# Layer 0's input projection as three fp32r products of split tokens and weights

### What is the reference?

```python
for l in range(DEPTH):                       # DEPTH = 2
    h_x = ln_modulate(x, sh1x, sc1x)         # shift and scale come from silu(c) @ w_mod[l]
    h_c = ln_modulate(ctx, sh1c, sc1c)
    proj_x = h_x @ w_in[l]
    proj_c = h_c @ w_in[l]                   # last layer: only the key and value columns
    qn_x, qr_x = mla_queries(proj_x, g_q[l], w_uq[l], rope)
    kn_x, kr_x, v_x = mla_keys(proj_x[..., OFF_KV:OFF_F], g_kv[l], w_uk[l], w_uv[l], rope)
    attn_x = latent_attention(...)
    y_x = mixer_out(proj_x, attn_x, w_ao[l], w_fo[l], w_out[l])   # Fourier mix, gates, output projection
    x = ln_affine(ALPHA * x + gt1x * y_x, ln1_g[l], ln1_b[l])
    # then a dense SwiGLU (layer 0) or 8 experts, top 2 (layer 1), with a residual of its own
```

### Which lines change?

The four chunks of layer 0's `w_in` join the split chunks, and the modulated tokens are split into `i_hi` and `i_lo`, two channel blocks at a time. The projection calls `mm3`, with waits for the token parts in its first group. The matmul of 160 - 128 = 32 rotary columns now takes 96 columns, so that they land on the same partitions. ScalarE, VectorE and GpSimd get the splits in their orders. The helpers that are called, unchanged:

```diff
--- before.py
+++ after.py
@@ -447,6 +447,8 @@
         a_lo = over("a_lo", [P, 2, 4, SEQ], at_a + 4 * 2 * 4 * SEQ)
 
 
+        i_hi = over("i_hi", [P, KD, NTOK], at_q + 4 * 4096)
+        i_lo = over("i_lo", [P, KD, NTOK], at_a)
         g_hi = over("g_hi", [P, KD, NTOK], at_q)
         g_lo = over("g_lo", [P, KD, NTOK], at_ht)
         o_hi = [over("o_hi_v", [P, 4, NTOK], at_v), over("o_hi_r", [P, 3, NTOK], at_r),
@@ -641,6 +643,7 @@
         fhi_ok, flo_ok = sem("fhi_ok"), sem("flo_ok")
         m_done, mhi_ok, mlo_ok = sem("m_done"), sem("mhi_ok"), sem("mlo_ok")
         y_mm, y_read = sem("y_mm"), sem("y_read")
+        ihi_ok, ilo_ok = sem("ihi_ok"), sem("ilo_ok")
         fg_mm, fu_mm, fg_sig, fa_done = sem("fg_mm"), sem("fu_mm"), sem("fg_sig"), sem("fa_done")
         fd_mm = sem("fd_mm")
         r_mm, r_taken, route_ready = sem("r_mm"), sem("r_taken"), sem("route_ready")
@@ -679,7 +682,7 @@
             arrive.append(per_slot[n % SLOTS])
 
 
-        is_split = [name[0] in SPLIT for name, _ in chunks]
+        is_split = [name[0] in SPLIT or name[:2] == ("in", 0) for name, _ in chunks]
         splits_before = [sum(is_split[:n]) for n in range(n_static + 1)]
         n_split = splits_before[n_static]
         split_list = [n for n in range(n_static) if is_split[n]]
@@ -965,28 +968,22 @@
                         mm(psum[part0:part0 + m, i, :], v[:, k, c0:c0 + m], h_t[:, k, :], start=(k == 0), stop=last,
                            sig=in_mm if last else None, free=slot_free if last and i else None)
 
-            def input_projection(l):
-                pe.wait_ge(ht_act, tiles_before[2 * l + 1])
-                pe.wait_ge(ht_dve, tiles_before[2 * l + 1])
-
-                groups = [(0, 0, 0, 0), (0, P, 0, 0), (1, 0, 0, 1), (1, P, 64, 1),
-                          (2, 0, 0, 0), (2, P, 0, 0), (3, 0, 0, 0), (3, P, 0, 0)]
-                for i, (ch, c0, part0, full) in enumerate(groups):
-                    name = ("in", l, ch)
-                    shape = (KD, 160 if ch == 1 else 256)
-                    v = slot_view(arrived(name), 0, shape)
-                    m = ROPE if part0 else P
-                    a = 0 if full else q0[l]
-                    if i >= 4:
-                        if i - 4 < 3:
-                            pe.wait_ge(in_act, 3 * l + i - 3)
-                        else:
-                            pe.wait_ge(in_dve, 5 * l + 1)
+            def input_projection():
+                groups = [(0, 0, P), (0, P, P), (1, 0, P), (1, P - 64, 64 + ROPE),
+                          (2, 0, P), (2, P, P), (3, 0, P), (3, P, P)]
+                for i, (ch, c0, m) in enumerate(groups):
+                    v = split_chunk(("in", 0, ch), (KD, 160 if ch == 1 else 256))
+                    if 4 <= i < 7:
+                        pe.wait_ge(in_act, i - 3)
+                    elif i == 7:
+                        pe.wait_ge(in_dve, 1)
                     for k in range(KD):
+                        if i == 0 and k % 2 == 0:
+                            pe.wait_ge(ihi_ok, k // 2 + 1)
+                            pe.wait_ge(ilo_ok, k // 2 + 1)
                         last = k == KD - 1
-                        mm(psum[part0:part0 + m, i % 4, a:NTOK], v[:, k, c0:c0 + m], h_t[:, k, a:NTOK],
-                           start=(k == 0), stop=last, sig=in_mm if last else None,
-                           free=slot_free if last and i in (1, 3, 5, 7) else None)
+                        mm3(psum[0:m, i % 4, :], [x[:, k, c0:c0 + m] for x in v], (i_hi[:, k, :], i_lo[:, k, :]),
+                            start=(k == 0), stop=last, sig=in_mm if last else None, free=w_used if last and i % 2 else None)
 
             def query_norm(l):
                 a = q0[l]
@@ -1564,7 +1561,7 @@
                 mod_reduce((0, cb))
             for l in range(DEPTH):
                 if l == 0:
-                    input_projection(0)
+                    input_projection()
                     pe.wait_ge(in_act, 3)
                     query_norm(0)
                     key_norm(0)
@@ -1711,10 +1708,23 @@
             raw_first(3)
             act.wait_ge(raw_dve, TT)
             act.wait_ge(raw_act, TT)
+            def first_hi(j):
+
+                act.wait_ge(ht_act, j + 1)
+                act.wait_ge(ht_dve, j + 1)
+                act.activation(i_hi[:, 2 * j:2 * j + 2, :], h_t[:, 2 * j:2 * j + 2, :], ACT.Copy).then_inc(ihi_ok, 1)
+
             modulate_first(0)
+            first_hi(0)
+            first_hi(1)
             mod_copy((0, EARLY_MOD[2]))
             mod_copy((0, EARLY_MOD[3]))
+            split_hi(0)
             modulate_first(1)
+            first_hi(2)
+            first_hi(3)
+            split_hi(1)
+            split_hi(2)
 
             def latent(l, i, bank):
 
@@ -1744,6 +1754,8 @@
                     for i in range(3):
                         act.wait_ge(in_mm, i + 1)
                         latent(0, i, i)
+                        if i == 1:
+                            split_hi(3)
                     root(0, 0)
                     root(0, 1)
                     for n in range(2 * FG):
@@ -2198,10 +2210,22 @@
             mod_take((0, EARLY_MOD[1]))
             dve.wait_ge(raw_act, TT)
             dve.wait_ge(raw_dve, TT)
+            def first_lo(j):
+                dve.wait_ge(ihi_ok, j + 1)
+                low(i_lo[:, 2 * j:2 * j + 2, :], h_t[:, 2 * j:2 * j + 2, :], i_hi[:, 2 * j:2 * j + 2, :]).then_inc(ilo_ok, 1)
+
             modulate_first(0)
+            first_lo(0)
+            first_lo(1)
             mod_take((0, EARLY_MOD[2]))
             mod_take((0, EARLY_MOD[3]))
             modulate_first(1)
+            split_lo(0)
+            first_lo(2)
+            first_lo(3)
+            split_lo(1)
+            split_lo(2)
+            split_lo(3)
 
             for l in range(DEPTH):
                 a = q0[l]
@@ -2718,6 +2742,8 @@
                 pool.tensor_tensor(w_lo[:, n % SLOTS, a:size], ring[:, n % SLOTS, a:size],
                                    w_hi[:, q % HIS, a:size].bitcast(F32), ALU.subtract).then_inc(lo_pool, 1)
 
+            for q in range(4):
+                split_lo(q)
             for l in range(DEPTH):
                 a = q0[l]
                 pool.wait_ge(kr_sum, l + 1)
```

### What does the profiler show before the change?

One profiled execution on the slowest core, in us unless ns is written; L12 is line 12 of the kernel. 1 busy time (PEld: TensorE's weight loads), 2 busy tenths in 40 slices (PEclk: granted clock), 3 DMA queues, 4 the chain that ended last, 5 costly groups with the idle time before them and its releaser, 6 DMA issues.

```text
span 2308.2 us, 33336 instructions
## 1 busy us (share of the span) xinstructions
PE 2090.3 (91%) x13189; PEld 1440.2 (62%) x13189; DVE 970.8 (42%) x1450; ACT 751.1 (33%) x1007; POOL 603.1 (26%) x346
## 2 busy tenths in 40 slices
PE   6988889997999999988888589999999999998886
PEld 3454457776877778854576456666565666666654
DVE  2234432267222346744324644333443333445545
ACT  2034542234222234234433232223332223334442
POOL 0012222251112224112224013333222333233441
PEclk8999999999999999999899689999999999999997
DMA  7210115452254445411166068999978999989993
GB/s 273 96 42 19 37 37 166 171 173 92 92 181 167 144 139 190 144 41 37 54 220 237 24 266 340 401 400 417 387 274 338 395 402 421 385 323 410 419 421 148
DMA packets 158815, 514.85 MB, mean 223 GB/s; under 512 B 8492, under 2 KB 72108, under 8 KB 115524
## 3 DMA queue, kind: packets, MB, share of 16 engines
q1 hardware_dynamic: 158660, 512.69, 58.5%
HBM read 511.61 MB, written 1.05 MB: 222 GB/s over the span
## 4 chain that ended last, share of the span: by engine, by line
PE 71%; issue 9%; DVE 8%; POOL 5%; DMA 3%; ACT 3%; SPq 0%; DVEq 0%; POOLq 0%; ACTq 0%
PE psum L842 68%; POOL w_lo L2764 3%; POOL reg_p L2741 1%; DVE w_lo L2075 1%; PE psum L1126 1%; DMA ring<-in_w_mod 1%; DVE stat L2284 1%; ACT w_hi L1640 1%; DMA ring<-in_w_out 1%; DVE reg_q L2277 1%; DMA ring<-in_w_in 1%; ACT lat_q L1654 1%; DMA e_ring<-in_experts 0%; POOL w_lo L2718 0%; PE psum L1539 0%
## 5 line engine op out<-in xcount | busy, mean ns | idle before, releaser
L2764 POOL TENSOR_TENSOR w_lo<-e_ring,w_hi 128x512 fp32r<-128x512 f32 x92 | 217.7, 2368 | 530.4 <-PE psum L842 337.8
L2718 POOL TENSOR_TENSOR w_lo<-ring,w_hi 128x512 fp32r<-128x512 f32 (+1 forms) x88 | 202.2, 2299 | 561.9 <-ACT w_hi L1640 561.9
L842 PE MATMUL psum<-e_ring,reg_q 128*32 128x128 f32 (+3 forms) x4272 | 302.5, 332 | 11.6 <-issue 3.4
L2075 DVE TENSOR_TENSOR w_lo<-ring,w_hi 128x1536 fp32r<-128x1536 f32 (+1 forms) x88 | 161.4, 1839 | 338.2 <-ACT w_hi L1640 338.1
L1640 ACT ACTIVATE w_hi<-ring 128x2048 fp32r<-128x2048 f32 (+1 forms) x88 | 161.2, 1834 | 353.7 <-DMA ring<-in_w_in 84.4
L842 PEld LDWEIGHTS psum<-e_ring,reg_q 128*32 128x32 f32 (+1 forms) x4272 | 182.1, 120 | 117.0 <-issue 66.1
L2075 DVE TENSOR_TENSOR w_lo<-e_ring,w_hi 128x1536 fp32r<-128x1536 f32 x92 | 170.7, 1858 | 160.8 <-PE psum L842 135.0
L1979 ACT ACTIVATE w_hi<-e_ring 128x2048 fp32r<-128x2048 f32 x92 | 175.7, 1911 | 176.6 <-DMA e_ring<-in_experts 174.4
L842 PE MATMUL psum<-h_hi,w_hi 128*128 128x512 f32 (+1 forms) x400 | 149.6, 374 | 11.4 <-issue 11.4
L842 PE MATMUL psum<-reg_q 96*128 96x512 f32 (+4 forms) x300 | 130.2, 561 | 19.1 <-ACT reg_v L1805 10.1
L842 PE MATMUL psum<-h_lo,w_hi 128*128 128x512 f32 (+1 forms) x400 | 147.3, 368 | 0.0
(11 more groups left out here) (306 smaller groups left out, 3761.9 us busy)
## 6 DMA issues: line engine op xcount, KB each, us to landing
e_ring<-in_experts SPq DMA_DIRECT2D x240, 1024.0 KB, 9.6
e_more<-in_experts SPq DMA_DIRECT2D x96, 1024.0 KB, 9.7
ring<-in_w_mod SPq DMA_DIRECT2D x48, 1024.0 KB, 7.8
ring<-in_w_in SPq DMA_DIRECT2D x22, 1024.0 KB, 5.3
ring<-in_w_ff_down SPq DMA_DIRECT2D x22, 1024.0 KB, 5.0
ring<-in_w_out SPq DMA_DIRECT2D x12, 1024.0 KB, 5.0
ring<-in_w_ff_gate SPq DMA_DIRECT2D x11, 1024.0 KB, 5.3
ring<-in_w_ff_up SPq DMA_DIRECT2D x11, 1024.0 KB, 5.4
```

The source lines that it names most:

```text
L842: ins = pe.matmul(o, lhs, rhs, start=start, stop=stop, **kw)
L2075: return dve.tensor_tensor(dst, src, hi.bitcast(F32), ALU.subtract)
L2718: pool.tensor_tensor(w_lo[:, n % SLOTS, a:size], ring[:, n % SLOTS, a:size], w_hi[:, q % HIS, a:size].bitcast(F32), ALU.subtract).then_inc ...
L2764: pool.tensor_tensor(lo_slot[slot][:, LO_DVE:SLOT], e_slot[slot][:, LO_DVE:SLOT], w_hi[:, (n_split + t) % HIS, LO_DVE:SLOT].bitcast(F32), ...
```

### How fast was the old version?

| | |
|---|---|
| median of 3 runs | 2315.37 us (2303.54 to 2316.22) |
| profiled execution | 2310.37 us, span 2308.2 us |
| TensorE busy | 2090.3 us, 91% of the span |
| VectorE, ScalarE, GpSimd busy | 970.8, 751.1, 603.1 us |
| share of the chain that ended last | PE 71%, issue 9%, DVE 8%, POOL 5% |
| 0 to 41.20 us | TensorE busy 21.85 us, granted clock 0.87, DMA share 1.00 |
| 41.20 to 98.30 us | TensorE busy 57.10 us, granted clock 0.97, DMA share 0.23 |
| 98.30 to 180.00 us | TensorE busy 72.23 us, granted clock 0.94, DMA share 0.19 |

### What was predicted before the run?

TensorE alone was taken to bound layer 0's input projection: 57.1 us removed, 43.6 added, 13.5 saved, less 2 for the later start, net 11.5 us. Expected 2303 us, range 2292 to 2311.

### Faster or slower?

Faster: a run takes 0.59% less time than it did.

The changed kernel takes 2293.72 us (median of 7 runs, 2286.78 to 2306.23), the kernel before 2309.69 us beside it (7 runs). The ratio is 0.9941, interval 0.9918 to 0.9964: 13.6 us faster, somewhere between 8 and 19 us; the two medians lie 16.0 us apart, inside that interval.

A forecast was written before the change was run, and what follows sets the result against it.

The forecast's parts named there:

- most likely within 1%: Whole kernel: time within 1% of the kernel before, chance 0.88; faster by over 1% 0.09, slower by over 1% 0.03.
- the starting value: Whole kernel: the time before, from three runs lying 13 us apart, from which 11.5 us was taken to reach 2303.
- The main cause: Layer 0's input projection: 192 fp32r products replace 64 fp32 matmuls on TensorE, with nothing overlapping, so time saved reaches the end.
- The products' rate: Layer 0's input projection: fp32r products start 0.68 us apart for three, 0.227 us each, as in the gate stage.
- That they would start only every 0.39 us: Rival in the projection: waits for parts break the row, 192 x 0.39 is 75 us, about 2335 us; no separate chance.
- The saving of the stream: Layer 0's input projection: 57.1 us of fp32 matmuls removed, 43.6 us of fp32r products added, 13.5 us less.
- the slow first microseconds cancel: Projection's start: both versions pay a slow clock for the first few microseconds, so that nearly cancels.
- The later start: Projection's start: splits ahead of it make TensorE start near 43.1 rather than 41.2, about 2 us lost.
- ScalarE's rounding of the first chunk in the wait for the modulation: Before the projection: ScalarE's part of the first weight chunk, issued from 27.25 us on, fits into that wait.
- GpSimd's part free: Splits around the projection: GpSimd has no other work there; no cost was put on its part.
- VectorE last: Before the projection: VectorE's part of the first chunk, 1.93 us, follows its modulation of half 1, which ended at 40.45.

### Why was the prediction right in its sum and wrong in its terms?

The forecast was 2303 us, 11.5 us faster, and most likely within 1%. Measured were 2293.7 us and a ratio of 0.9941 (0.9918 to 0.9964), and 0.9932 (0.9913 to 0.9952) when both were run again. The 2303 started from the three runs known then, 2315.37 us; seven runs gave 2309.69, so over half of the 9.6 us between forecast and measurement is the starting value.

The main cause is the one forecast: three fp32r products of 512 columns start within 0.68 us, while one fp32 matmul of the same size takes two records of 0.43 us. That moved the first square root behind the projection, the mark of its end, from 100.04 and 99.65 us in two traces of before to 91.30 and 91.40 in two of the change, 8.5 us, and this is the larger part of the gain. With all the splits kept but fp32 matmuls in place of the products the kernel took 2309.31 us (ratio 0.9993, 0.9981 to 1.0005) and the gain was gone. With the changed stage padded by 38 further products it took 2304.88 us (0.9975), so 8 to 10 us of the gain went with the 8.2 us that the root moved back.

- The products' rate was right: 0.227 us each once the clock is full, three within 0.68 to 0.69 us. That they would start only every 0.39 us, as long as their records last, did not come about.
- The saving of the stream was sized too high. The forecast took 57.1 - 43.6 = 13.5 us, but the 57.1 held the slow first matmuls and the end of the last one, and the 43.6 did not. At full clock the difference is 64 x 0.857 - 192 x 0.227 = 11.3 us. This is the step that failed.
- It also said that the slow first microseconds cancel. In the trace of before the fp32 records run at the low clock from 41.19 to 44.59 us, 3.4 us; in that of the change from 43.32 to 48.07, 4.75 us. At half rate that is 0.7 us more lost, and 1.0 in the second pair of traces (40.97 to 44.20 against 43.16 to 48.39).
- The later start was right in size: 2.0 us forecast, 2.13 measured (43.32 for 41.19), and 2.2 in the second pair of traces (43.16 for 40.97). The way there was another, and that the size came out is partly luck. The forecast had ScalarE's rounding of the first chunk in the wait for the modulation, GpSimd's part free and VectorE last. In the first trace the rounding began at 38.12 and held ScalarE's modulation back from 39.07 to 39.94; VectorE's part was done at 42.09, and GpSimd's quarter, at 43.21, let TensorE start. In the second VectorE was last, after a modulation of 2.33 us in place of 1.38.
- Together 11.3 - 0.7 - 2.1 = 8.5 us in the first pair and 11.3 - 1.0 - 2.2 = 8.1 in the second; the root came 8.7 and 8.3 us earlier.
- What was not forecast are the 5 to 7 us that the whole gained beyond the stage; the first interval, from 8 us up, would allow none, the second would not. The padded change, its root level with before, kept 5.8 us (ratio 0.9975, 0.9961 to 0.9989); with the splits alone the root came 2.6 us later and the time did not grow. The kernel before, timed in the place of a changed one, gave 0.9995 (0.9979 to 1.0011), so the order of the runs is not behind it.

Where that surplus comes from stays open. Part of it goes with TensorE's clock: attention of layer 0 took 180.8 and 178.6 us in two traces of before, at a granted clock of 0.91 and 0.92, and 175.8 and 176.8 us after, at 0.94, with the same instructions. From the root to the end, however, the change took 2200.5 us in one trace and 2207.5 in the other, before 2208.2 and 2208.5, so single traces differ by as much as the surplus. Nor is it all in the mean clock: at a mean granted clock of 0.955 four executions of the change took 2294.6 us on average and thirteen of before 2308.4, still 13.8 us apart. Whether the splits have a part in it is not settled. With only 10 further fp32 matmuls added to the projection of the kernel before, attention took 174.4 us at 0.95, so it can be that short without them; but that kernel's total, 6.0 us slower (2.8 to 9.5), shows no surplus clear of the 8.6 us that the ten matmuls cost.

So the forecast overestimated the stage by 3 us and knew nothing of the surplus, and the two errors partly cancelled: that the sum came out near the measured gain is in part luck.

### What carries over to other kernels?

Compare a split stage at full clock on both sides: three fp32r products against one fp32 matmul save a fifth of the stream at 512 columns (0.68 for 0.86 us), and the splitting that stands ahead of the first product is paid, here 2.1 us of 11.3. Take the slow first microseconds out of both sides, or leave them in both. A mark just behind the changed stage shows what the stage gave. When the whole moves by more, pad the stage back and pad the kernel before as well, and compare executions of the same mean granted clock: one trace of each is not enough, since a trace can be of the fastest or the slowest execution.

### What did the runs show of the hardware?

The slow stretch at the projection's start is not the same in every trace. In the trace of the change TensorE had no matmul between about 38.8 and 43.32 us, and the next products then started 0.43 us apart, the rate of 1.2 GHz, until 47.72; from 48.07 on they started 0.227 us apart, at 2.4 GHz. The Trainium skill, page "TensorE: Matmul & The Clock Gate", section "Wait — 56ns, not 53.3ns?", gives 426.7 ns between the starts of 512 columns when cold and 215.7 ns when warm. The cold figure agrees with these rows; the warm one is 5% shorter than the 0.227 us measured, where each product loads its own weights. That the later start lengthened the slow stretch is not shown: the kernel before with ten more matmuls further on had the same 2.4 us without a matmul ahead of the projection as before, and its stretch lasted from 41.84 to 47.03 us, where that of before ended at 44.59.

An fp32 matmul of 512 columns left two records 0.43 us apart at full clock, in the weight loads of before:

```profile
43.06 0.34 PEld L842 LDWEIGHTS psum<-h_t,ring 128*128 128x128 f32 x1 [0.52 <-issue]
43.92 0.34 PEld L842 LDWEIGHTS psum<-h_t,ring 128*128 128x128 f32 x1 [0.52 <-issue]
44.59 0.19 PEld L842 LDWEIGHTS psum<-h_t,ring 128*128 128x128 f32 x1 [0.33 <-issue]
45.02 0.19 PEld L842 LDWEIGHTS psum<-h_t,ring 128*128 128x128 f32 x1 [0.24 <-issue]
```

The starts lie 0.86 us apart at the low clock and 0.43 after it rose, so at full clock a whole matmul costs 0.86 us, as much as 3.8 products of 0.227 us. The Trainium skill, page "FP8 and Floating Point Precision", section "TensorE Precision Notes", says that true FP32 makes four passes through the array; the 3.8 come near it.

VectorE and GpSimd slowed each other. The four modulation instructions of VectorE took 1.38 us when GpSimd was idle and 2.36 in the padded change, where GpSimd's split ran into them; GpSimd's same split took 1.26 us there and 3.10 in the first trace of the change:

```profile
38.71 2.36 DVE L2200 TENSOR_SCALAR h_t<-h_t,modcol 128x256 f32<-128x256 f32 x4
39.01 1.26 POOL L2744 TENSOR_TENSOR w_lo<-ring,w_hi 128x512 fp32r<-128x512 f32 x1 [38.57 <-ACT w_hi L1639]
40.99 1.75 DVE L2089 TENSOR_TENSOR w_lo<-ring,w_hi 128x1536 fp32r<-128x1536 f32 x1
```

The Trainium skill, page "SBUF — State Buffer", section "Who interferes with whom", says that the two engines share a pair of ports and that, where both want it, whichever issues first holds it for a whole instruction. That fits: VectorE's modulation was longer by 0.98 us where GpSimd's split took 1.26, and GpSimd's split by 1.84 us where VectorE's own took 1.75. Which instruction was issued first is not seen in these rows.

The time of one kernel goes largely with its mean granted clock. The 29 executions of the kernel before on one chip ran from 2303.76 to 2317.08 us; the one at 0.957 took 2304.40, the two at 0.950 took 2316.02 and 2317.08, about 1.7 us for 0.001.
